# The causal mask of 64-frame chunks, folded into the score product of a fused MLA, GLA and MoE layer

## The chip, the core and the metric

The kernel runs on one core of a Trainium2 chip. The metric is the device time of one execution in microseconds (us), as a median of several runs.

## What is computed

One layer of a streaming encoder trunk is applied to 512 frames of a new stream (the prompt) and to 32 next frames of a running stream (the sample) with 256 past frames in a cache. The layer has a latent attention (MLA, 8 heads), a gated linear attention (GLA), gates and an output projection, then a mixture of 32 experts of which each frame uses two. The part that the change touches is the attention's scores and their mask:

```python
def attend_block(qn, qp, q_pos, k_nope, k_pe, v, k_pos):
    scale = 1.0 / math.sqrt(NOPE_DIM + ROPE_DIM)
    s = (jnp.einsum("bqhd,bkhd->bhqk", qn, k_nope) + jnp.einsum("bqhr,bkr->bhqk", qp, k_pe)).astype(jnp.float32) * scale
    allowed = (k_pos[None, :] // CHUNK) <= (q_pos[:, None] // CHUNK)
    s = jnp.where(allowed[None, None], s, -jnp.inf)
    p = jax.nn.softmax(s, axis=-1).astype(v.dtype)
    return jnp.einsum("bhqk,bkhd->bqhd", p, v)
```

CHUNK is 64: a frame sees its own chunk of 64 frames and all earlier ones. A query's or key's 96 channels are 64 without position (`NOPE_DIM`) and 32 rotated ones (`ROPE_DIM`).

## The kernel before

Five engines run their own instruction lists and meet at semaphores; the order of each list is written out by hand. The program runs once through these stages: norm and transposition of the frames; projections (`product`, line 1062), each a 128-column tile of a weight times all 544 frames, in three products of split operands; attention; GLA; branches and output projection; routing; 32 experts with their weights streamed from memory, 2 MB at a time (`load_expert`, line 824); and the sum of each frame's two experts. The sync queue issues the loads in order. Its first expert loads wait for the last branch projection and its merge, since their buffers lie where the mixers' tiles lay.

**Operands of the scores.** `qT[:, h, :]` holds head h's queries, channels on partitions. ScalarE writes all 128 partitions of it from the projection, scaled and negated (line 1780); partitions 96 to 127 hold the swapped rotary half for the moment. On VectorE `rotate` (lines 2169 to 2179) multiplies partitions 64 to 95 and 96 to 127 with cosines and sines from `cst` and adds the two products into partitions 64 to 95 (lines 2172, 2173, 2176). So `qT` has 96 rows of use. `kcat[n][:, a, :]` holds the keys of one head of a pair: ScalarE copies 64 channels from the key projection (line 1793), VectorE the 32 rotated ones, common to all heads, once for both buffers (line 2214). VectorE runs the eight rotations in a row, and only then the softmax's first instruction.

**Attention** goes through 40 units: 4 head pairs, 5 query tiles (four of 128 prompt frames, one of 32 sample frames), 2 heads. For unit u, TensorE runs `scores(u)` (line 1185, two hardware instructions each), then a third of a later projection tile as filling (line 1062), then the transposition of unit u-2's probabilities (line 1202), and every other unit the product with the values (line 1216). `scores(u)` waits for the exponentials of unit u-2, since it writes the same PSUM bank. VectorE takes the row minimum of a score tile (line 2226; the scores are negated), ScalarE the exponential with the row sum (line 1806), VectorE normalises (lines 2232, 2234).

**The mask.** A prompt tile of 128 queries sees all keys up to its own 128; within these last 128, the first 64 queries must not see the last 64 keys. A second matmul into the same PSUM tile adds 1e30 there: `qlow` (one row, ones for the first 64 queries) times `khigh` (one row, 1e30 for the last 64 keys), both bfloat16 (line 1189). It runs for the 32 units of prompt tiles; the 8 of sample tiles need none, and there the score matmul ends the group itself. VectorE sets the two rows with four memsets at the program's start (lines 2120 to 2123).

Of the kernel before, what the change touches and what calls it, by code (L numbers as in the profile page):

```python
# [25 lines left out]
BF16 = mybir.dt.bfloat16  # L26
# [3 lines left out]
P = 128  # L30
D = 1024
SEQ, DEC, PAST = 512, 32, 256
TOK = SEQ + DEC
# [4 lines left out]
EPS = 1e-6  # L38
HEADS, Q_LORA, KV_LORA, NOPE, ROPE, VD = 8, 256, 128, 64, 32, 64
QK = NOPE + ROPE  # L40
ATT_SCALE = float(1.0 / np.sqrt(QK))
GH, DK, DV, RANK = 4, 128, 256, 16
SUB = 32
# [11 lines left out]
BIG = 1e30  # L55
# [32 lines left out]
def shape_constants():  # L88
    c = np.zeros((P, NCONST), np.float32)

    def put(name, a):
        at, n = CONST_AT[name]
        c[:, at:at + n] = a

    r = np.arange(P)
    put("ident", np.eye(P))
    put("tri16", (r[:, None] <= r[None, :]) / 16.0)
    put("causal", r[None, :] <= r[:, None])
    put("before", r[:, None] < r[None, :])
    half = ROPE // 2  # L100
    inv = np.float32(10000.0) ** (-np.arange(half, dtype=np.float32) / np.float32(half))
    pos = np.concatenate([np.arange(SEQ), PAST + np.arange(DEC)]).astype(np.float32)
    ang = (pos[None, :] * inv[:, None].astype(np.float32)).astype(np.float32)
    rope = np.zeros((P, TOK), np.float32)
    rope[64:80] = rope[80:96] = np.cos(ang)
    rope[96:112], rope[112:128] = -np.sin(ang), np.sin(ang)
    put("rope", rope)
    put("iota4", np.arange(GROUPS) - 64.0)
    put("iota32", np.arange(NE) * 1.0)
    put("over_base", NMAIN - SLOTS - np.arange(NE) * float(SLOTS))  # L110
    put("round", np.full(NE, ROUND))
    put("blocks", np.arange(NOVER) * float(SLOTS))
    put("neg_lane", -1.0 * np.arange(SLOTS))
    put("iota_blk", ROUND + np.arange(NBLK) * float(SLOTS))
    put("token", r[:, None] + P * np.arange(NT) - float(VACANT))
    put("half", 1.0 * (r[:, None] >= SLOTS))
    return c
# [175 lines left out]
def _build(nc, t, ctx):  # L293
# [22 lines left out]
    R = Region(BASE)  # L316
# [3 lines left out]
    mean128 = R("mean128", [P, P])  # L320
    ones = R("ones", [P, P])
    eps_col = R("eps_col", [P, 1])
    qlow = R("qlow", [1, P], BF16)
    khigh = R("khigh", [1, P], BF16)
    before_b = R("before_b", [P, P], BF16)
    ones_b = R("ones_b", [P, P], BF16)
    shift_b = R("shift_b", [1, NE], BF16)
# [38 lines left out]
    qT = A("qT", [P, HEADS, TOK])  # L366
    KC = A.at
    kcat = [A(f"kcat{n}", [P, 2, KEYS]) for n in range(2)]
# [131 lines left out]
    def con(name, rows=P):  # L500
        at, n = CONST_AT[name]
        return cst[0:rows, at:at + n]
# [3 lines left out]
    bank = ctx.enter_context(nc.psum_tensor("bank", [P, 4, 512], F32))  # L506
# [53 lines left out]
    q_ready = sem("q_ready")  # L560
# [5 lines left out]
    scores_ready = sem("scores_ready")  # L566
# [442 lines left out]
    def _(pe):  # L1009
# [71 lines left out]
        for i in range(NT):  # L1081
            r = ROWS[i]
# [3 lines left out]
            for k in range(KD):  # L1086
                at = (k % 4) * P
                mm = pe.transpose(bank[:, 2 * (i % 2) + k // 4, at:at + r], xn[i % 2][0:r, k * P:(k + 1) * P], ident[0:r, 0:r])
# [5 lines left out]
        for n, (w, r) in enumerate(((whi[0], hT_hi), (wlo[0], hT_hi), (whi[0], hT_lo))):  # L1094
# [4 lines left out]
            for half in range(2):  # L1099
# [4 lines left out]
                for k in range(KD):  # L1104
                    mm = pe.matmul(proj[:, taken[1], half, 0:HALF], w[:, k * P:(k + 1) * P], r[:, k, half * HALF:(half + 1) * HALF],
                                   start=(n == k == 0), stop=(n == 2 and k == KD - 1))
# [11 lines left out]
        for i in range(NT):  # L1118
            r = ROWS[i]
# [3 lines left out]
            mm = pe.matmul(bank[0:r, 2, lat_col(1, i):lat_col(1, i) + 1], kvs[:, tok], mean128[:, 0:1], start=True, stop=True)  # L1123
# [5 lines left out]
        for n in (1, 0):  # L1129
            for i in range(NT):  # L1130
                r = ROWS[i]
                mm = pe.transpose(lat_row(n)[:, i * P:i * P + r], lat[0:r, lat_col(n, i):lat_col(n, i) + 1].to_broadcast([r, P]),
                                  ident[0:r, 0:r])
# [5 lines left out]
        for b in range(4):  # L1139
            mm = pe.transpose(bank[:, 0, b * P:(b + 1) * P], caches[:, b // 2, b % 2, :], ident)  # L1140
# [18 lines left out]
        for b in range(7):  # L1159
            o, slot = take("V", b)  # L1160
            r = P if b < 6 else DEC
# [10 lines left out]
        def scores(u):  # L1172
            hp, i, a = UNITS[u]
            h = 2 * hp + a
            r, q0, k0, n = unit_shape(i)
            if i == 0 and a == 0:
                ko = OUT_INDEX["K", hp]
                pe.wait_ge(proj_read[ko % 2], ko // 2 + 1)
                pe.wait_ge(q_ready, h + 2)
            if u == 0:  # L1180
                pe.wait_ge(kcat_pe, 1)
                pe.wait_ge(out_copied, 1)
            if u >= 2:
                pe.wait_ge(exp_done, u - 1)
            mm = pe.matmul(bank[0:r, u % 2, 0:n], qT[0:QK, h, q0:q0 + r], kcat[hp % 2][0:QK, a, k0:k0 + n],  # L1185
                           start=True, stop=(i == 4))
            if i < 4:

                mm = pe.matmul(bank[0:r, u % 2, n - P:n], qlow[0:1, :], khigh[0:1, :], start=False, stop=True)  # L1189
            mm.then_inc(scores_ready, 1)  # L1190

        def key_blocks(i):
            return [(b, P, b) for b in range(i + 1)] if i < 4 else [(0, P, 4), (1, P, 5), (2, DEC, 6)]
# [155 lines left out]
        for c in range(NT):  # L1349
# [17 lines left out]
            for n in range(8):  # L1367
                h = n // 2
                out = proj[:, slot, n // 4, (n % 4) * P:(n % 4) * P + L]
                mm = pe.matmul(out, vtok[0:L, c, n * P:(n + 1) * P], attT[0:L, h, 0:L], start=True, stop=(c == 0))  # L1370
                if c:
                    mm = pe.matmul(out, S_st[:, h, (n % 2) * P:(n % 2 + 1) * P], exQ1[:, h, :], start=False, stop=True)
# [41 lines left out]
        for h in range(GH):  # L1414
            for j in range(2):
                mm = pe.matmul(bank[:, 1, h * DEC:(h + 1) * DEC], mean256[:, :], osq_d[:, 2 * h + j, :], start=(j == 0), stop=(j == 1))
# [75 lines left out]
        for i in range(NT):  # L1492
            r = ROWS[i]
            mm = pe.matmul(totals, ones_b[0:r, :], picks[0:r, i, :], start=False, stop=(i == NT - 1))
# [106 lines left out]
        with pe.If(n_more > 0):  # L1601
            pe.wait_ge(yo_ready, NE - 2)
            with pe.Fori(0, NOVER) as b:
                with pe.If(b < n_more):
                    pe.wait_ge(more_x, b * 16 + 16)
                    for k in range(KD):
                        mm = pe.transpose(bank[:, k // 4, (k % 4) * P:(k % 4 + 1) * P], turned(xsb2)[:, k, :], ident)
# [490 lines left out]
    def _(dve):  # L2098
        step = Steps(dve, dve_seq)
        v = nc.vector  # L2100
# [16 lines left out]
        v.memset(S_smp[:, 0:2, :], 0.0).then_inc(root_set, 1)  # L2117
        v.memset(mean256[:, :], 1.0 / 256)
        v.memset(mean128[:, :], 1.0 / 128)
        v.memset(qlow[0:1, 0:64], 1.0)  # L2120
        v.memset(qlow[0:1, 64:P], 0.0)
        v.memset(khigh[0:1, 0:64], 0.0)
        v.memset(khigh[0:1, 64:P], BIG)
        v.memset(w_rt[:, :, GROUPS + NE:], 0.0)
        v.memset(caches[:, 1, :, 0:64], 0.0)
        v.memset(caches[:, 1, :, 96:P], 0.0)
# [39 lines left out]
        v.tensor_tensor(halves(glr3[32:32 + RANK, :]), ps[0:RANK], halves(glr3[0:RANK, :]).bitcast(F32), ALU.subtract)\  # L2166
            .then_inc(proj_read[o % 2], 1)

        def rotate(src, outs, done):

            step.settle()
            step(v.tensor_tensor(rtmp[64:96, 0, :], src[64:96], con("rope")[64:96], ALU.mult))
            step(v.tensor_tensor(rtmp[64:96, 1, :], src[96:128], con("rope")[96:128], ALU.mult))
            step.settle()
            for dst, c0, n in outs:
                last = v.tensor_tensor(dst, rtmp[64:96, 0, c0:c0 + n], rtmp[64:96, 1, c0:c0 + n], ALU.add)
            last.then_inc(done, 1)
            dve.wait_ge(done, rotated[done.name])
            rotated[done.name] += 1
# [31 lines left out]
        dve.wait_ge(cqn_ready, 1)  # L2211
        for n in range(2):
            for a in range(2):
                last = v.tensor_copy(kcat[n][64:96, a, :], kpeA[64:96, :])
        last.then_inc(kcat_pe, 1)
        for h in range(HEADS):
            o = OUT_INDEX["uq", h]
            dve.wait_ge(proj_read[o % 2], o // 2 + 1)
            rotate(qT[:, h, :], ((qT[64:96, h, :], 0, TOK),), q_ready)


        def maximum(u):
# [483 lines left out]
```

## Time and profile before

| | us |
|---|---|
| median of three runs | 1103.74 |
| lowest and highest | 1100.39, 1105.07 |
| span of the profiled execution | 1101.6 |
| TensorE busy in it | 1004.5 |
| VectorE busy | 390.0 |
| ScalarE busy | 281.0 |
| GpSimd busy | 218.9 |

The span is the time from the first to the last instruction of one execution under the profiler; that execution has no other time of its own, and its span lies among the three runs' times. Busy time counts an engine's own work, not waits. TensorE is listed twice, as PE (matmuls) and PEld (loads of the stationary operand, which run beside matmuls). The ends of matmuls are modelled, so the distance from one start to the next says more than a duration. The chain is the work that ended last, followed back from the end.

### The profile page before, as it was taken

To read this page: it belongs to the slowest core of one execution; us is meant where nothing else is said; L and a number is where in the kernel's file an instruction comes from. 1 tells how busy PE (TensorE), PEld (TensorE's weight loads), DVE (VectorE), ACT (ScalarE), POOL (GpSimd) and SP (SyncE) were. 2 spreads that over 40 slices of the span, in tenths; PEclk is the share of its full clock that TensorE was granted. 3 is DMA by queue.
4 is the path that set the end of the run, shared out by engine and by line. 5 is a ranking of instruction groups with operands and counts; after the bars stand their busy time and mean duration, and the time that the engine had idled before them with its cause. 6 is when DMAs were issued, how large, how long until landed. Compare 5 with 4: busy or idle time off the path is not lost.

```text
span 1101.6 us, 15368 instructions
## 1 busy us (share of the span) xinstructions
PE 1004.5 (91%) x6369; PEld 696.1 (63%) x6369; DVE 390.0 (35%) x732; ACT 281.0 (26%) x456; POOL 218.9 (20%) x126
## 2 busy tenths in 40 slices
PE   8999999989999999999999899988787779877895
PEld 6996778869998799999997333333333433333232
DVE  7246333342786583322445211211101111111027
ACT  5435444455465452222215000000000000000012
POOL 0331121203221453443220011111001110011000
PEclk9999999999999999999999999988898899899898
DMA  9332512113211133343386999999999999999994
GB/s 232 79 90 77 180 41 58 39 39 96 58 41 49 48 97 86 116 130 96 124 364 245 373 424 427 425 425 426 429 427 427 428 426 429 429 426 425 423 412 152
DMA packets 108943, 267.57 MB, mean 243 GB/s; under 512 B 21821, under 2 KB 88797, under 8 KB 95666
## 3 DMA queue, kind: packets, MB, share of 16 engines
q1 hardware_dynamic: 104178, 258.06, 61.1%
q0 software_dynamic: 4704, 8.64, 2.1%
q8 instruction: 46, 0.75, 0.3%
q14 instruction: 15, 0.12, 0.0%
HBM read 256.12 MB, written 18.17 MB: 249 GB/s over the span
## 4 chain that ended last, share of the span: by engine, by line
PE 38%; DMA 26%; DVE 4%; issue 2%; ACT 1%; SPq 0%; DVEq 0%; POOLq 0%; ACTq 0%
DMA we<-in_w_exp_up 24%; PE proj L1062 18%; PE proj L1543 11%; PE proj L1559 3%; DMA zc<-expert_out 1%; PE bank L1389 1%; PE bank L1439 1%; DMA expert_out<-yo,sidx 1%; PE bank L1569 1%; PE proj L1345 1%; DVE x_rows L2637 1%; DVE xsT L2564 1%; ACT ex L1890 1%; PE proj L1545 0%; DVE x_rows L2644 0%
## 5 line engine op out<-in xcount | busy, mean ns | idle before, releaser
L1543 PE MATMUL proj<-we,xsT 128*64 128x512 f32 x512 | 249.1, 644 | 69.6 <-DMA we<-in_w_exp_up 61.5
L1545 PE MATMUL proj<-we,xsT 128*64 128x512 f32 x512 | 249.5, 644 | 0.0
L916 POOL TENSOR_TENSOR wlo<-raw,whi 128x1024 fp32r<-128x1024 f32 x68 | 156.2, 2298 | 382.1 <-PE proj L1062 358.9
L1543 PEld LDWEIGHTS proj<-we,xsT 128*64 128x64 f32 x512 | 73.2, 149 | 209.4 <-issue 193.4
L1062 PE MATMUL proj<-hT_hi,whi 128*128 128x272 f32 x688 | 146.4, 294 | 0.2 <-ACT grs L1824 0.2
L1062 PE MATMUL proj<-hT_hi,wlo 128*128 128x272 f32 x688 | 144.7, 292 | 0.0
L1062 PE MATMUL proj<-hT_lo,whi 128*128 128x272 f32 x688 | 144.5, 292 | 0.0
L2556 DVE TENSOR_TENSOR hg<-hg,proj 64x512 f32<-64x512 f32 x32 | 22.1, 690 | 309.1 <-ACT hg L2062 295.9
L2062 ACT ACTIVATE hg<-proj 64x512 f32<-64x512 f32 x30 | 17.7, 590 | 424.0 <-PE proj L1545 424.0
L1559 PE MATMUL proj<-we,hT 128*64 128x512 f32 x256 | 115.2, 592 | 2.0 <-DVE hT L2559 1.1
L1560 PE MATMUL proj<-we,hT 128*64 128x512 f32 x256 | 115.2, 593 | 0.0
L1062 PEld LDWEIGHTS proj<-hT_hi,whi 128*128 128x128 f32 x688 | 109.0, 190 | 3.1 <-issue 0.9
L1062 PEld LDWEIGHTS proj<-hT_lo,whi 128*128 128x128 f32 x688 | 109.1, 190 | 1.6 <-issue 0.9
L1062 PEld LDWEIGHTS proj<-hT_hi,wlo 128*128 128x128 f32 x688 | 108.6, 191 | 1.6 <-issue 0.9
L954 POOL DMA_INDIRECT expert_out<-yo,sidx x30 | 29.8, 994 | 388.1 <-DVE sidx L2576 388.1
L1708 ACT CAST whi<-raw 128x1024 fp32r<-128x1024 f32 x70 | 69.7, 997 | 111.3 <-PE proj L1062 103.7
L1559 PEld LDWEIGHTS proj<-we,hT 128*64 128x64 f32 x256 | 34.8, 137 | 69.7 <-issue 67.9
L1545 PEld LDWEIGHTS proj<-we,xsT 128*64 128x64 f32 x512 | 73.1, 148 | 1.2
L2573 DVE COPY yo<-proj 128x512 f32<-128x512 f32 x30 | 20.7, 691 | 66.1 <-PE proj L1560 66.1
L1560 PEld LDWEIGHTS proj<-we,hT 128*64 128x64 f32 x256 | 34.8, 137 | 0.7
L2226 DVE TENSOR_REDUCE stat<-bank 128x1 f32<-128x128 f32 (+4 forms) x40 | 19.2, 482 | 45.1 <-PE bank L1189 39.5
L1185 PE MATMUL bank<-kcat,qT 96*128 96x128 f32 (+4 forms) x80 | 30.0, 456 | 0.4 <-ACT kcat L1793 0.4
(372 smaller groups left out, 1407.6 us busy)
## 6 DMA issues: line engine op xcount, KB each, us to landing
we<-in_w_exp_gate SPq DMA_DIRECT2D x31, 2048.0 KB, 32.1
we<-in_w_exp_up SPq DMA_DIRECT2D x31, 2048.0 KB, 36.5
we<-in_w_exp_down SPq DMA_DIRECT2D x31, 2048.0 KB, 38.8
raw<-in_w_in SPq DMA_DIRECT2D x43, 512.0 KB, 3.8
x_rows<-in_x_prompt SPq DMA_DIRECT2D x8, 512.0 KB, 4.8
raw<-in_w_branch_b SPq DMA_DIRECT2D x8, 512.0 KB, 3.9
raw<-in_w_out SPq DMA_DIRECT2D x8, 512.0 KB, 4.0
zc<-expert_out SPq DMA_DIRECT2D x4, 1024.0 KB, 17.6
```

Source lines behind the costliest of these rows:

```text
L916: nc.gpsimd.tensor_tensor(lo[:, 0:c], raw[n % NRAW][:, 0:c], hi[:, 0:c].bitcast(F32), ALU.subtract).then_inc(w_split, 1)
L954: pool.indirect_dma_start(out=ys[:, :], out_offset=bass.IndirectOffsetOnAxis(ap=sidx[s][:, 0:1], axis=0), in_=yo[:, s, :], in_offset=None, ...
L1062: mm = pe.matmul(proj[:, slot, half, 0:HALF], w[:, at:at + P], r[:, k, half * HALF:(half + 1) * HALF], start=(m == 0), stop=(m == len(term ...
L1185: mm = pe.matmul(bank[0:r, u % 2, 0:n], qT[0:QK, h, q0:q0 + r], kcat[hp % 2][0:QK, a, k0:k0 + n], start=True, stop=(i == 4))
L1543: pe.matmul(proj[0:SLOTS, s, 0, :], xsT[:, k, cols], wg[:, k * FF:(k + 1) * FF], start=(k == 0), stop=(k == KD - 1))
L1545: mm = pe.matmul(proj[64:64 + SLOTS, s, 0, :], xsT[:, k, cols], wu[:, k * FF:(k + 1) * FF], start=(k == 0), stop=(k == KD - 1))
L1559: pe.matmul(proj[0:SLOTS, s, 1, :], hT2[:, s, k, :], wd[:, k * D:k * D + FF], start=(k == 0), stop=(k == 3))
L1560: mm = pe.matmul(proj[64:64 + SLOTS, s, 1, :], hT2[:, s, k, :], wd[:, k * D + FF:(k + 1) * D], start=(k == 0), stop=(k == 3))
L1708: nc.scalar.copy(whi[n % NHIGH][:, 0:c], raw[n % NRAW][:, 0:c]).then_inc(w_high, 1)
L2226: v.tensor_reduce(stat[0:r, 1, u:u + 1], bank[0:r, u % 2, 0:n], AX.X, ALU.min).then_inc(negmax_ready, 1)
L2556: v.tensor_tensor(hg[0:SLOTS, s, :], hg[0:SLOTS, s, :], proj[64:64 + SLOTS, s, 0, :], ALU.mult).then_inc(done, 1)
L2573: v.tensor_copy(yo[:, s, :], proj[:, s, 1, :])
```

## The change

The mask moves into the contraction. Four more rows, 96 to 99, are given to both operands, one for each prompt tile of 128 frames. In row 96 + i a query has 1 if it is in the first half of tile i, a key has 1e30 if it is in the second half of tile i. Their product is 1e30 where query and key are of one tile and the mask applies, and 0 elsewhere. Both patterns stand in rows of the constants' rotary table that were zero, so they come with a load that exists already. VectorE copies the keys' pattern into both buffers of `kcat`, with zeros behind column 544, and each head's queries' pattern into `qT`, once the rotation no longer needs those partitions. The score matmul contracts 100 rows, and `qlow`, `khigh` and their matmul are gone.

```diff
+    late_key = np.arange(SEQ) % P >= P // 2
+    for i in range(SEQ // P):
+        mine = np.arange(SEQ) // P == i
+        rope[KMASK + i, 0:SEQ] = BIG * (mine & late_key)
+        rope[QMASK + i, 0:SEQ] = mine & ~late_key
     put("rope", rope)
...
-            mm = pe.matmul(bank[0:r, u % 2, 0:n], qT[0:QK, h, q0:q0 + r], kcat[hp % 2][0:QK, a, k0:k0 + n],
-                           start=True, stop=(i == 4))
-            if i < 4:
-
-                mm = pe.matmul(bank[0:r, u % 2, n - P:n], qlow[0:1, :], khigh[0:1, :], start=False, stop=True)
-            mm.then_inc(scores_ready, 1)
+            pe.matmul(bank[0:r, u % 2, 0:n], qT[0:QK + TILES, h, q0:q0 + r], kcat[hp % 2][0:QK + TILES, a, k0:k0 + n],
+                      start=True, stop=True).then_inc(scores_ready, 1)
...
-        v.memset(qlow[0:1, 0:64], 1.0)
-        v.memset(qlow[0:1, 64:P], 0.0)
-        v.memset(khigh[0:1, 0:64], 0.0)
-        v.memset(khigh[0:1, 64:P], BIG)
...
-        def rotate(src, outs, done):
+        def rotate(src, outs, done, marks=None):
 
             step.settle()
             step(v.tensor_tensor(rtmp[64:96, 0, :], src[64:96], con("rope")[64:96], ALU.mult))
             step(v.tensor_tensor(rtmp[64:96, 1, :], src[96:128], con("rope")[96:128], ALU.mult))
             step.settle()
+            if marks is not None:
+                v.tensor_copy(marks, con("rope")[QMASK:QMASK + TILES])
...
         for n in range(2):
             for a in range(2):
+                v.memset(kcat[n][QK:QK + TILES, a, TOK:], 0.0)
+                v.tensor_copy(kcat[n][QK:QK + TILES, a, 0:TOK], con("rope")[KMASK:KMASK + TILES])
                 last = v.tensor_copy(kcat[n][64:96, a, :], kpeA[64:96, :])
...
-            rotate(qT[:, h, :], ((qT[64:96, h, :], 0, TOK),), q_ready)
+            rotate(qT[:, h, :], ((qT[64:96, h, :], 0, TOK),), q_ready, qT[QK:QK + TILES, h, :])
```

Here `TILES` is 4, `KMASK` 0 and `QMASK` 32, and `QK` is 96 as before.

How the lists of instructions read at two places. TensorE at the first two units, before (a number behind a name is the buffer's; L1168 is the key projection, L1062 the filling):

```order
L1168 MATMUL proj<-ckvA,w_kv 128x400 x4
L1185 MATMUL bank<-kcat_93,qT 128x128
L1189 MATMUL bank<-khigh,qlow 128x128
L1185 MATMUL bank<-kcat_93,qT 128x128
L1189 MATMUL bank<-khigh,qlow 128x128
L1062 MATMUL proj<-hT_hi,whi_79 128x272 x2
```

And TensorE there in the changed kernel, to the third unit, where lines 1070, 1176 and 1193 are the former 1062, 1168 and 1185:

```order
L1176 MATMUL proj<-ckvA,w_kv 128x400 x4
L1193 MATMUL bank<-kcat_91,qT 128x128 x2
L1070 MATMUL proj<-hT_hi,whi_77 128x272 x2
L1070 MATMUL proj<-hT_lo,whi_77 128x272 x2
L1070 MATMUL proj<-hT_hi,wlo_79 128x272 x2
```

The one-row matmul behind each score product is gone, and the score product itself reports the tile as ready.

VectorE at the end of the last head's rotation, before (L2226 is the softmax's row minimum of units 0 and 1):

```order
L2172 TENSOR_TENSOR rtmp<-qT,cst 32x544
L2173 TENSOR_TENSOR rtmp<-qT,cst 32x544
L2176 TENSOR_TENSOR qT<-rtmp 32x544
L2226 TENSOR_REDUCE stat<-bank 128x1 x2
L2232 RECIPROCAL stat<-stat 128x1
```

And VectorE there in the changed kernel, where L2176 is the new copy, L2178 the sum and L2230 the row minimum:

```order
L2172 TENSOR_TENSOR rtmp<-qT,cst 32x544
L2173 TENSOR_TENSOR rtmp<-qT,cst 32x544
L2176 COPY qT<-cst 4x544
L2178 TENSOR_TENSOR qT<-rtmp 32x544
L2230 TENSOR_REDUCE stat<-bank 128x1 x2
L2236 RECIPROCAL stat<-stat 128x1
```

Each of the eight rotations has one instruction more, and the first row minimum stands behind all eight.

## Rows read from the trace of the kernel before

**Rows 1.** The page's parts 1 and 4: busy engines; the chain by engine.

```profile
PE 1004.5 (91%) x6369; PEld 696.1 (63%) x6369; DVE 390.0 (35%) x732; ACT 281.0 (26%) x456; POOL 218.9 (20%) x126
...
PE 38%; DMA 26%; DVE 4%; issue 2%; ACT 1%; SPq 0%; DVEq 0%; POOLq 0%; ACTq 0%
```

**Rows 2.** Stretches: length; busy PE, PEld, DVE, ACT, POOL (instructions); granted clock; DMA, GB/s.

```profile
97.00:230.00 133.00, 132.76 (x950) 105.36 (x950) 48.56 (x146) 57.92 (x146) 28.28 (x12) 1.00 0.24 70
...
240.15:243.56 3.41, 3.41 (x16) 3.31 (x15) 2.16 (x4) 3.40 (x5) 0.00 (x0) 0.50 0.00 0
243.56:246.97 3.41, 3.41 (x28) 3.35 (x27) 0.68 (x1) 1.93 (x5) 0.00 (x0) 1.00 0.00 0
...
619.02:622.44 3.42, 3.42 (x10) 0.98 (x8) 0.00 (x0) 0.00 (x0) 0.00 (x0) 0.50 0.95 359
```

**Rows 3.** TensorE's waits from 97 to 230 us: total us, times, longest.

```profile
PE bank L1185 <- ACT kcat L1793: 0.4, 1, 0.4
PE proj L1062 <- ACT grs L1824: 0.2, 1, 0.2
```

**Rows 4.** The sync queue's waits, 480 to 720 us.

```profile
SPq L824 <- PE proj L1062: 35.7, 1, 35.7
```

**Rows 5.** The mask's line, then TensorE's timeline: start, us, what, [idle before].

```profile
L1189 PE MATMUL bank<-khigh,qlow x32: 224/225/225, 97.4 to 229.5; 1*128 1x128 bf16 x32
...
93.65 2.95 PE L1168 MATMUL proj<-ckvA,w_kv 128*128 128x400 f32 x8
...
125.40 0.67 PE L1185 MATMUL bank<-kcat,qT 96*32 96x288 f32 x2
126.00 0.40 PE L1062 MATMUL proj<-hT_lo,whi 128*128 128x272 f32 x1
...
181.34 0.81 PE L1185 MATMUL bank<-kcat,qT 96*128 96x384 f32 x2
182.08 0.23 PE L1189 MATMUL bank<-khigh,qlow 1*128 1x128 bf16 x1
182.23 0.39 PE L1062 MATMUL proj<-hT_lo,whi 128*128 128x272 f32 x1
```

**Rows 6.** VectorE's timeline: the rotations' beginning, and what follows their end.

```profile
75.67 0.93 DVE L2172 TENSOR_TENSOR rtmp<-qT,cst 32x544 f32<-32x544 f32 x1 [11.15 <-ACT qT L1780]
76.63 0.72 DVE L2173 TENSOR_TENSOR rtmp<-qT,cst 32x544 f32<-32x544 f32 x1
77.39 0.72 DVE L2176 TENSOR_TENSOR qT<-rtmp 32x544 f32<-32x544 f32 x1
...
98.03 0.29 DVE L2226 TENSOR_REDUCE stat<-bank 128x1 f32<-128x128 f32 x1
```

**Rows 7.** Timeline of ScalarE and TensorE's loads: the first exponential, third score tile.

```profile
98.65 1.28 ACT L1806 ACT_TABLE_LOAD   x1
99.94 0.37 ACT L1806 ACTIVATE prob<-bank,stat 128x128 f32<-128x128 f32 x1
...
100.45 0.30 PEld L1185 LDWEIGHTS bank<-kcat,qT 96*128 96x128 f32 x2 [0.24 <-ACT prob L1806]
```

**Rows 8.** VectorE's timeline: one key copy, two of them, and a longer copy.

```profile
62.50 0.57 DVE L2214 COPY kcat<-kpeA 32x800 f32<-32x800 f32 x1
...
62.50 1.05 DVE L2214 COPY kcat<-kpeA 32x800 f32<-32x800 f32 x2
...
55.40 0.73 DVE L2199 CAST cqn_hi<-cq 128x1088 fp32r<-128x1088 f32 x1 [0.17 <-DVEq L2198]
```

**Rows 9.** Timeline of GpSimd and of VectorE during the rotations.

```profile
80.07 2.54 POOL L916 TENSOR_TENSOR wlo<-raw,whi 128x1024 fp32r<-128x1024 f32 x1 [4.06 <-PE proj L1062]
...
80.39 2.80 DVE L2172 TENSOR_TENSOR rtmp<-qT,cst 32x544 f32<-32x544 f32 x1
```

**Rows 10.** TensorE's timeline: two single waits among the experts' products.

```profile
609.03 0.64 PE L1543 MATMUL proj<-we,xsT 128*64 128x512 f32 x1 [1.38 <-DVE xsT L2564]
...
617.63 0.66 PE L1552 MATMUL bank<-cst,hg 64*128 64x64 f32 x4 [1.50 <-DVE hg L2556]
```

More of the change, by code:

```diff
@@ L40 @@
 QK = NOPE + ROPE
+TILES = SEQ // P
+KMASK, QMASK = 0, 32
 ATT_SCALE = float(1.0 / np.sqrt(QK))
@@ L322, in _build @@
     eps_col = R("eps_col", [P, 1])
-    qlow = R("qlow", [1, P], BF16)
-    khigh = R("khigh", [1, P], BF16)
     before_b = R("before_b", [P, P], BF16)
```

## The prediction

> **What bounds the kernel now.** I read the page's busy shares and its chain first. TensorE is busy for 1004.5 us of the 1101.6 us span, and the chain that ended last is 38% TensorE and 26% DMA [rows 1]: a long front half that TensorE sets, then a stream of expert weights that the DMA engines set. The edit lies in the front half, in attention. The table by stretches shows that stage: from 97 to 230 us TensorE is busy 132.76 of 133.00 us at full granted clock, VectorE 48.56 and ScalarE 57.92 [rows 2]. The list of waits says the same: TensorE waited twice in it, 0.4 and 0.2 us [rows 3]. So a TensorE slot that goes away in attention is time that goes away, as long as nobody else becomes late. Does it reach the end? The sync queue held its first expert loads until TensorE's projections were done, 35.7 us in its longest wait for them [rows 4], so the DMA-bound half starts from a TensorE event and moves with it. I take an early or late microsecond at 240 us as the same microsecond at the end.
>
> **Removed: 32 mask matmuls.** Each is one row by 128 columns, and 32 are listed, 0.225 us long by the model [rows 5]. What counts is the slot, start to next start. At 182.08 a mask starts and the next projection matmul starts at 182.23; the 32 pairs read 0.15 or 0.16, and I take 0.155. Does the slot vanish whole, or does its successor then pay a hand-over that the mask paid before? The sample tile has no mask and answers it: its two score instructions of 288 columns start at 125.40 and the next projection at 126.00, 0.60 us. A masked tile's two of 384 columns start at 181.34 and its mask at 182.08, 0.74 us [rows 5]. The difference, 0.14 us, is about what 192 further columns cost at the 0.84 ns a column of the 128-row products (8 x 400 columns in about 2.7 us of starts, 2.95 with the last one's tail [rows 5]), so the successor of a mask-less tile starts where the mask starts now. 32 x 0.155 = 4.95 us. The first two belong to units 0 and 1, ahead of a wait that I make longer below, so 0.31 us of them is swallowed: **30 x 0.155 = 4.65 us** count.
>
> The Trainium skill (TensorE: Matmul & The Clock Gate, section "Back-to-back issue gap") gives a stream of load-and-matmul pairs about 81 ns a matmul at 128 columns. By that the masks would be worth 30 x 0.081 = 2.4 us, and the sum below would end near +1.2 us. The trace does not agree, with 155 ns a slot.
>
> **Changed: the score product contracts 100 rows instead of 96.** It has the same 80 instructions and columns. The nearest rows are the 96-row scores and the 128-row products above, at nearly the same price a column; 100 lies between them, so nothing. The other bound is a doubling, a rival below.
>
> **Added where it is covered.** VectorE writes four memsets and four 4-row copies into the key tiles. They stand among its key-tile copies, behind which it idles 11.15 us until ScalarE delivers the first query tile [rows 6]. At no more than 0.9 us a pair, 3.6 us fit in that idle time. Without the cover they would go straight on top of the next item. The four memsets removed from the start stand ahead of a wait for the first rows and are worth nothing.
>
> **Added where it is not covered: eight copies of the query marks.** Each head's rotation gets a 4 x 544 copy between its second product and its sum. From 75.67 us VectorE runs the eight rotations without a gap, and the first row minimum of the softmax is queued behind all of them: it starts at 98.03, although its scores were ready before [rows 6]. On ScalarE the first exponential starts at 99.94, right after an activation table load from 98.65 that lasts 1.28 us; TensorE's third score tile waits for this exponential (0.24 us at 100.45) [rows 7]. So the rotations may end 99.94 - (98.03 + 0.29) = **1.6 us** later at no cost; beyond that TensorE waits.
>
> Price of one copy: the trace has no 4-row copy. A 32 x 800 copy lasts 0.57 us; one of 1088 elements a row lasts 0.73 [rows 8]. That is 0.57 ns an element, so 0.42 us for 544. What matters is again start to next start. Two copies of the key part, the same partitions in and out, start so that two of them take 1.05 us from first start to last end: the second starts 0.49 after the first and overlaps it [rows 8]. The rotation's own products change partitions from one to the next, and there the next starts some 0.03 us after the end (76.63 to 77.39, 0.72 long) [rows 6]. The new copy reads partitions 32 to 35 and writes 96 to 99 between instructions that work on 64 to 96, so I take the second pattern: 0.42 + 0.03 = **0.45 us**, 8 x 0.45 = 3.6. The bounds are 0.33 (0.49 scaled to 544 elements) and 0.75 (a two-input operation of the same length).
>
> The Trainium skill (VectorE: DVE Perf Modes, section "Two Vector instructions with no wait between them") says that an instruction whose input or output begins in another group of 32 partitions than the last one's starts only when all earlier ones have finished. By that, too, it is 0.45; without it the copies would cost 0.33. The spacing of the rotation's rows agrees.
>
> GpSimd splits weights twice in this stretch, and a VectorE operation that meets it is stretched from 0.72 to 2.80 us [rows 9]. GpSimd is started by TensorE and does so at the same times; which operation it meets changes, and I add 0.1 us. The exponential is late by 3.6 + 0.1 - 1.6 = **2.1 us**, and TensorE with it. TensorE also arrives there 0.3 us earlier, so it idles about 2.6 us in one piece. Behind it only score tile 2 waits, and everything in TensorE's order after that.
>
> **What the idle piece does to the clock.** In this trace a single TensorE wait of 1.50 us at 617.63 was followed by 0.50 of the granted clock (1.2 GHz) from 619.02; one of 1.38 us at 609.03 was not [rows 2, 10]. 2.6 us are well past both, so I expect one stretch at 1.2 GHz behind it. The stretch at 240.15 lasted 3.41 us and held 16 matmuls where the next 3.41 us at 2.4 GHz held 28 [rows 2]: 3.41 x (1 - 16/28) = **1.5 us** lost in full TensorE work.
>
> **Sum.** -4.65 + 2.1 + 1.5 = **-1.05 us**. The profiled execution's span of 1101.6 becomes 1100.5. Nothing around the span changes; the span lies 2.1 us under the median of the three runs, 1103.74, and inside their 1100.39 to 1105.07. Against that median I forecast **1102.6 us**.
>
> **The rivals.**
> - No fall of the clock: the wait may lie so that the granted clock stays at 2.4 GHz. For it speaks the 1.38 us wait that left it full; against it the 1.50 us wait that did not, and this one is longer than both [rows 10]. -4.65 + 2.1 = -2.55: 1101.2.
> - The marks overlap like the key copies: 8 x 0.33 = 2.6, late by 1.1 us, too short a wait for the clock. -4.65 + 1.1 = -3.55: 1100.2. The change of partitions speaks against it.
> - **Slower: the mask's slot is mostly a hand-over that stays.** Place: score to projection in 30 tiles. If the successor inherits it, only the mask's 128 columns go. At full clock 28 projection matmuls of 272 columns fit in 3.41 us [rows 2], 0.122 each, so 128 columns are 0.057 us: 30 x 0.057 = 1.7, and -1.7 + 2.1 + 1.5 = +1.9: 1105.6. It decides once a removed mask gives back under 3.6 / 30 = 0.12 us. The sample tile's 0.60 us speaks against it.
> - 100 rows cost more than 96, since 96 ends on a group of 32 and 100 does not. Doubled, the scores' 80 instructions with 25,000 columns at 0.84 ns add 21 us: 1124. The 128-row products at the same price speak against it.
> - The change does not do what it says, in that nothing reaches the end, because the expert stream takes up the difference: 1103.7. The sync queue's wait speaks against it.
>
> **How the numbers follow.** Chances: forecast 0.55, no fall of the clock 0.20, overlapping marks 0.08, slot that stays 0.10, nothing reaches the end 0.05, dearer rows 0.02. The range takes in all but the last and part of the two outermost, with the runs' own spread: 1099.0 to 1106.0. A measurement of this kernel can tell 0.5%, 5.5 us, from no change. No gain above reaches it: even all 32 slots, 4.95 us, fall short. Faster 0.03, same 0.93, slower 0.04.
>
> **What would show it.** The mask line's group gone and the score tile's start-to-projection spacing unchanged (0.6 us at 288 columns, 0.74 at 384): the slot is saved whole. Eight copies of 0.42 us in VectorE's rows, the first row minimum near 101.7 instead of 98.03, the first exponential near 102, and a TensorE wait of some 2.6 us before the third score tile, released by ScalarE's exponential. A stretch at 0.50 granted clock within a few microseconds of it. Attention's last product some 1 us earlier than 239. I am wrong if the wait is under 1 us (marks cheaper), if score spacings grow by a tenth (slot stays), or if the score instructions themselves take longer.

## The result, and the profile after

The changed kernel takes 1097.08 us (median of six runs, 1095.23 to 1099.74). Beside it on the same chip the kernel before took 1100.95 (1100.39 to 1105.07). The ratio is 0.9946 (95% interval 0.9927 to 0.9965), a gain of 3.9 to 8.0 us; the two medians alone differ by 3.87. A second comparison gave 0.9949 (0.9926 to 0.9971), from medians of 1097.78 and 1103.64, 5.86 apart. The forecast was 1102.6, its range 1099.0 to 1106.0: the time lies below it, in both comparisons. A gain had been forecast, of about 1 us; it is 3.9 by the first pair of medians and 5.9 by the second.

The page's busy engines and its chain by engine after, as in [rows 1]:

```profile
PE 993.7 (91%) x6337; PEld 689.1 (63%) x6337; DVE 396.4 (36%) x744; ACT 280.9 (26%) x456; POOL 219.1 (20%) x126
...
PE 38%; DMA 26%; DVE 4%; issue 2%; ACT 1%; SPq 0%; DVEq 0%; POOLq 0%; ACTq 0%
```

TensorE has the 32 matmuls less and 10.8 us less to do. VectorE has 12 instructions more and 6.4 us more: four 4-row copies into the keys and eight into the queries; the four memsets only moved.

How much of it falls in attention? I take it from the start of its first score product to the start of the first gate product behind it. The two ends on TensorE's timeline, first of before and then of after (start, us, instruction, idle before it):

```profile
97.01 0.49 PE L1185 MATMUL bank<-kcat,qT 96*128 96x128 f32 x2 [0.40 <-ACT kcat L1793]
...
239.28 1.38 PE L1247 MATMUL bank<-w_g,glr 96*128 96x512 f32 x4 [0.52 <-DVE oa_lo L2245]
```

```profile
97.63 0.71 PE L1193 MATMUL bank<-kcat,qT 100*128 100x128 f32 x4 [0.40 <-ACT kcat L1797]
...
233.94 1.86 PE L1251 MATMUL bank<-w_g,glr 96*128 96x512 f32 x4 [0.52 <-DVE oa_lo L2249]
```

Before it is 142.27 us, after 136.31: **5.96 us less**, which lies inside the measured gain's interval. The same stretches as windows, before, then after, then the piece of after at half clock (columns as in [rows 2]):

```profile
97.01:239.28 142.27, 138.56 (x1008) 108.90 (x1009) 53.42 (x162) 62.25 (x159) 28.43 (x12) 1.00 0.24 69
```

```profile
97.63:233.94 136.31, 129.08 (x977) 108.83 (x977) 58.16 (x168) 62.03 (x159) 28.50 (x12) 0.99 0.25 72
...
104.51:107.92 3.41, 3.41 (x16) 3.23 (x15) 0.29 (x1) 0.77 (x3) 0.00 (x0) 0.50 0.00 0
```

In attention TensorE's busy time falls by 9.48 us, although some of it now runs at half clock; its idle time (length less busy) rises from 3.71 to 7.23. Most of that is one wait, in the list of TensorE's waits of after:

```profile
PE bank L1193 <- ACT prob L1810: 2.9, 1, 2.9
PE bank L1206 <- ACT probT L1820: 1.5, 2, 1.2
```

The two profiled executions lie further apart than the medians, 1101.6 and 1093.4 us of span. Before's had a second stretch at half clock at 390.33, next to one at 383.50; after's has one, at 377.57. That pair is not near the edit, and I count nothing of it. The first expert load still follows TensorE: the sync queue issued it at 545.28 in before and at 538.45 in after.

### The profile page after: what moved, and what is told of

Read it like the earlier page. It is cut to its first block, busy times and chain, and to the rows that moved or that the text cites. A ratio compares the mean times of both kernels' runs of the same rounds, so it can differ in the third digit from the quotient of the medians.

```text
span 1093.4 us, 15316 instructions
## 1 busy us (share of the span) xinstructions
PE 993.7 (91%) x6337; PEld 689.1 (63%) x6337; DVE 396.4 (36%) x744; ACT 280.9 (26%) x456; POOL 219.1 (20%) x126
## 4 chain that ended last, share of the span: by engine, by line
PE 38%; DMA 26%; DVE 4%; issue 2%; ACT 1%; SPq 0%; DVEq 0%; POOLq 0%; ACTq 0%
DMA we<-in_w_exp_up 24%; PE proj L1070 18%; PE proj L1547 11%; PE proj L1563 3%; DMA zc<-expert_out 1%; PE bank L1393 1%; DMA expert_out<-yo,sidx 1%; PE bank L1443 1%; DVE xsT L2568 1%; PE bank L1573 1%; DVE x_rows L2641 1%; PE proj L1349 1%; ACT ex L1894 1%; DVE x_rows L2648 0%; PE proj L1549 0%
## 5 line engine op out<-in xcount | busy, mean ns | idle before, releaser
L2230 DVE TENSOR_REDUCE stat<-bank 128x1 f32<-128x128 f32 (+4 forms) x40 | 19.2, 481 | 38.8 <-PE bank L1193 38.8
L1193 PE MATMUL bank<-kcat,qT 100*128 100x128 f32 (+4 forms) x80 | 30.1, 461 | 3.3 <-ACT prob L1810 2.9
```

Of the source, the lines that this page charges most:

```text
L1193: pe.matmul(bank[0:r, u % 2, 0:n], qT[0:QK + TILES, h, q0:q0 + r], kcat[hp % 2][0:QK + TILES, a, k0:k0 + n], start=True, stop=True).then_i ...
L2230: v.tensor_reduce(stat[0:r, 1, u:u + 1], bank[0:r, u % 2, 0:n], AX.X, ALU.min).then_inc(negmax_ready, 1)
```

## The experiments

The wait, the half clock and the copies came out as forecast (the section on the prediction has them). What did not fit was the masks: the 32 matmuls, at a slot of 0.155 us, should have been worth 4.95 us, and TensorE's busy time in attention fell by twice that. In the rows of a 256-column tile, before:

```profile
141.07 0.70 PE L1185 MATMUL bank<-kcat,qT 96*128 96x256 f32 x2
141.70 0.22 PE L1189 MATMUL bank<-khigh,qlow 1*128 1x128 bf16 x1
141.86 0.52 PE L1062 MATMUL proj<-hT_hi,whi 128*128 128x272 f32 x2
142.21 0.41 PE L1062 MATMUL proj<-hT_lo,whi 128*128 128x272 f32 x2
142.46 0.42 PE L1062 MATMUL proj<-hT_hi,wlo 128*128 128x272 f32 x2
```

and after:

```profile
142.63 0.70 PE L1193 MATMUL bank<-kcat,qT 100*128 100x256 f32 x2
142.98 0.60 PE L1070 MATMUL proj<-hT_hi,whi 128*128 128x272 f32 x2
143.42 0.41 PE L1070 MATMUL proj<-hT_lo,whi 128*128 128x272 f32 x2
143.67 0.41 PE L1070 MATMUL proj<-hT_hi,wlo 128*128 128x272 f32 x2
```

(A row of several instructions starts a new row where the operand changes, so the first pair of filling products after is drawn together with the score's second instruction; only starts are compared.) From the first score start to the second filling row it is 1.14 us before and 0.79 after: **0.35 us saved a tile, not 0.155**. Instruction by instruction, start to start, as means of the 256-column tiles: before, the second score instruction to the mask took 311 ns, the mask to the first filling product 155, that one to the second 230, together 696. After, the second score instruction to the first filling product, and on to the second, takes 343. Undisturbed, a filling product takes 125 ns, and a score instruction of 256 columns 213, at 0.83 ns a column (256, 384 and 512 columns behind a transposition take 220, 326 and 433). For the mask's own 128 columns the prediction's estimate is 57 (one of the 28 products that it counted is a gate product of 512 columns; by 125 ns for 272 columns it is 59). So there were losses of about 98, 98 and 105 ns: ahead of the mask, behind it, and once more one product later. The filling rows show the last to the naked eye: 141.86 to 142.21 is 0.35, and every later pair is 0.25.

What the losses are made of can be read from the loads of the stationary operands (PEld) of the same two tiles, before:

```profile
141.70 0.09 PEld L1189 LDWEIGHTS bank<-khigh,qlow 1*128 1x128 bf16 x1 [0.33 <-issue]
141.86 0.30 PEld L1062 LDWEIGHTS proj<-hT_hi,whi 128*128 128x128 f32 x2
142.09 0.31 PEld L1062 LDWEIGHTS proj<-hT_lo,whi 128*128 128x128 f32 x2
```

and after:

```profile
142.63 0.30 PEld L1193 LDWEIGHTS bank<-kcat,qT 100*128 100x128 f32 x2
142.95 0.41 PEld L1070 LDWEIGHTS proj<-hT_hi,whi 128*128 128x128 f32 x2
```

After, the filling's first load starts at 142.95, together with the second score instruction: it runs beside it, and the filling then goes on without a loss. Before, the mask's load starts only with the mask itself, 0.31 us behind the second score instruction's start, about 0.1 us after its 213 ns are over, and the filling's first load likewise only with the filling, at 141.86. So around the mask a load does not run beside the product in front of it. It starts after a **gap** of about 0.1 us, and its own product has to stand still for it. Where nothing else holds them, two loads of 128 float32 columns start 107 to 109 ns apart, which is the third loss of 105 to within a few ns: it stands behind the first filling product's recorded start, but it is that product's uncovered load.

**Theory D** (where the expectations use that letter, this is meant): TensorE loses time when it goes from a product that uses the whole array to one that uses only a part of it, or back, about 0.1 us a loss. How few rows or columns count as a part is for the experiments. A mask makes two such changes and three losses: two gaps, and the uncovered load of the filling (the mask's own bfloat16 load is too short to be told apart). The rivals: every separate accumulation costs such a slot, whatever its shape; the change of data type costs it (scores and filling are float32, the mask bfloat16); or the gain comes from something else in the edit, and the mask inside the contraction has a price of its own that hides part of it.

### The mask taken out of the kernel before

```diff
-                           start=True, stop=(i == 4))
-            if i < 4:
-                mm = pe.matmul(bank[0:r, u % 2, n - P:n], qlow[0:1, :], khigh[0:1, :], start=False, stop=True)
+                           start=True, stop=True)
```

> The kernel before with the mask matmul left out (no mask at all) and the contraction still 96 rows; no marks, no wait in front of the third score tile. Theory D: TensorE loses about 0.1 us at each change between a product that fills the whole array and one that fills a part of it, and a one-row mask causes three such losses: score to mask, mask to first filling product, first to second. By D the second score instruction of a 256-column tile is followed by the second filling product 0.34 us later (before: 0.70), and the time falls by about 32 x 0.35 = 11 us less a microsecond of waits at attention's end: 1090 to 1092. Rival K: it is the step from 96 to 100 rows, which reach the last quarter of the array, that took the losses away; with 96 rows they stay as in the sample tile (0.54 us), and the time falls by 5 us to about 1096. Rival T: it is the change of type, bfloat16 between float32 products; here it says the same as D.

Measured: 1093.28 us against 1104.28, ratio 0.9907 (0.9878 to 0.9935). Attention takes 132.56 us, 9.71 less than before. Its window:

```profile
97.20:229.76 132.56, 127.51 (x976) 107.38 (x977) 54.56 (x162) 62.05 (x159) 28.50 (x12) 1.00 0.25 74
```

Busy time is 11.05 us less, 32 x 0.345, and 1.34 come back as longer waits of TensorE (idle 5.05 against 3.71). The saving is the removed instruction's alone: 0.35 us each, with nothing put in its place and the contraction still at 96 rows, so rival K of the expectation is out.

### The mask with 128 rows, with 64 rows, and in float32

Three kernels keep a mask matmul of 128 columns behind each score product and change its shape or type. The BIG of each row is divided by the number of rows. With 128 rows (with 64, the same edit with 64 in place of 128):

```diff
-    qlow = R("qlow", [1, P], BF16)
-    khigh = R("khigh", [1, P], BF16)
+    qlow = R("qlow", [128, P], BF16)
+    khigh = R("khigh", [128, P], BF16)
...
-                mm = pe.matmul(bank[0:r, u % 2, n - P:n], qlow[0:1, :], khigh[0:1, :], start=False, stop=True)
+                mm = pe.matmul(bank[0:r, u % 2, n - P:n], qlow[0:128, :], khigh[0:128, :], start=False, stop=True)
```

> The kernel before with the mask matmul kept in bfloat16, but over 128 rows (ones times 1e30/128 in every row) instead of one. D: the mask now fills the array like its neighbours, the three losses go, and a mask costs only its 128 columns, about 0.055 us: 1101 - 32 x 0.30 = about 1091.5 to 1093. Rival T (bfloat16 between float32 products is what costs): nothing changes, 1101. Rival K says as D or nothing, since the scores keep 96 rows: it is told apart by the run without a mask.

> The kernel before with the bfloat16 mask over 64 rows, half of the array. D: a half is still another division of the array than the neighbours', so the losses stay: 1101, mask slot 0.155 us. If the loss depends on how few rows there are, it is halved or gone: 1092 to 1096. Rival T: 1101.

And one row in float32 (the two rows lie in one of 192 and share its 64 zeros):

```diff
-    qlow = R("qlow", [1, P], BF16)
-    khigh = R("khigh", [1, P], BF16)
+    mask_rows = R("mask_rows", [1, 192])
+    qlow, khigh = mask_rows[:, 0:P], mask_rows[:, 64:192]
...
-        v.memset(khigh[0:1, 0:64], 0.0)
```

> The kernel before with the one-row mask in float32 instead of bfloat16. D: the three losses stay, and the float32 product takes two instructions of 0.107 us in place of one of 0.053: 32 x 0.16 = 5 us slower, about 1106. Rival T: the type no longer changes, so the losses go and only the longer product stays: 32 x (0.16 - 0.30) = 4.5 us faster, about 1096.5.

The same tile on TensorE's timeline, 128 rows, then 64 rows, then float32:

```profile
139.74 0.70 PE L1185 MATMUL bank<-kcat,qT 96*128 96x256 f32 x2
140.28 0.22 PE L1189 MATMUL bank<-khigh,qlow 128*128 128x128 bf16 x1
140.31 0.50 PE L1062 MATMUL proj<-hT_hi,whi 128*128 128x272 f32 x2
140.65 0.41 PE L1062 MATMUL proj<-hT_lo,whi 128*128 128x272 f32 x2
```

```profile
140.76 0.70 PE L1185 MATMUL bank<-kcat,qT 96*128 96x256 f32 x2
141.39 0.23 PE L1189 MATMUL bank<-khigh,qlow 64*128 64x128 bf16 x1
141.55 0.52 PE L1062 MATMUL proj<-hT_hi,whi 128*128 128x272 f32 x2
141.91 0.41 PE L1062 MATMUL proj<-hT_lo,whi 128*128 128x272 f32 x2
```

```profile
140.75 0.70 PE L1185 MATMUL bank<-kcat,qT 96*128 96x256 f32 x2
141.38 0.48 PE L1189 MATMUL bank<-mask_rows 1*128 1x128 f32 x2
141.80 0.52 PE L1062 MATMUL proj<-hT_lo,whi 128*128 128x272 f32 x2
142.15 0.41 PE L1062 MATMUL proj<-hT_hi,wlo 128*128 128x272 f32 x2
```

| us | first score start to second filling row | attention | time | ratio (95%) |
|---|---|---|---|---|
| one row, bfloat16 (before) | 1.14 | 142.27 | 1104.28 | 1 |
| 64 rows, bfloat16 | 1.15 | 142.34 | 1104.07 | 1.0001 (0.9984 to 1.0019) |
| 128 rows, bfloat16 | 0.91 | 135.46 | 1094.51 | 0.9922 (0.9894 to 0.9950) |
| one row, float32 | 1.40 | 150.24 | 1110.66 | 1.0068 (1.0045 to 1.0092) |
| no mask matmul | 0.79 | 132.56 | 1093.28 | 0.9907 (0.9878 to 0.9935) |

A mask of 128 times as many rows, of the same type and columns, in the same place, is 6.81 us cheaper in attention. That rules out a price of this size for any accumulation as such, and for the change of type: at 128 rows both are still there, and the float32 row, with no change of type, still stands 308 ns behind the second score instruction. It is the part of the array that the instruction takes. 64 rows cost what one row costs, to 0.01 us a tile. Two expectations were off in size, and the loads account for both. The 128-row mask costs 0.11 us a tile above none, not the 0.055 of its columns. The score-to-mask distance is 216 ns, without a loss. The first filling load starts with the mask, at 140.28, and the mask's columns are too short to cover its 107 ns; from the mask to the second filling product it is 240 ns, where the filling's 125 and such a load make 232. And the float32 row cost 8.0 us of attention and 6.4 (by the medians) to 7.5 (by the ratio) of time, not 5: the matmul is then two instructions of about 107 ns each, and between them there are 213. That is a fourth loss, of 106, and again an uncovered load. The four, 97, 106, 93 and 105 ns, are a gap and a load at each of the two changes.

### The query marks moved behind the softmax's start

The other half of the forecast was the 2.1 us wait and the 1.5 us of half clock. Here six of the eight query-mark copies leave the rotations and come one a unit, behind the softmax of that unit; TensorE waits for a head's marks from the second pair on.

```diff
+                if hp:
+                    pe.wait_ge(kcat_pe, h + 1)
...
-            rotate(qT[:, h, :], ((qT[64:96, h, :], 0, TOK),), q_ready, qT[QK:QK + TILES, h, :])
+            rotate(qT[:, h, :], ((qT[64:96, h, :], 0, TOK),), q_ready,
+                   qT[QK:QK + TILES, h, :] if h < 2 else None)
...
+            if 3 <= u < HEADS + 1:
+                v.tensor_copy(qT[QK:QK + TILES, u - 1, :], con("rope")[QMASK:QMASK + TILES]).then_inc(kcat_pe, 1)
```

> The changed kernel with the query marks of heads 2 to 7 copied after the softmax of units 2 to 7, where VectorE has idle time, instead of within the rotations. Theory W: the eight copies are what makes the first row minimum late and TensorE idle, and the idle piece is what lets the clock fall. By W the six copies' 2.7 us leave the rotations, the wait shrinks from 2.9 to about 0.7 us, no stretch of 0.50 follows near 104 us, and the time falls by 2.2 + 1 to 1.5 us against the changed kernel: about 0.991 to 0.992 of the kernel before. Rival: the wait has another cause (the table load, the key copies), and nothing moves: 0.9946.

TensorE's timeline, then one of the late copies on VectorE's, then a window of the place:

```profile
98.58 0.71 PE L1195 MATMUL bank<-kcat,qT 100*128 100x128 f32 x4 [0.40 <-ACT kcat L1799]
...
102.03 0.70 PE L1195 MATMUL bank<-kcat,qT 100*128 100x256 f32 x2 [0.74 <-ACT prob L1812]
...
231.14 1.64 PE L1253 MATMUL bank<-w_g,glr 96*128 96x512 f32 x4 [0.52 <-DVE oa_lo L2252]
```

```profile
106.24 0.43 DVE L2263 COPY qT<-cst 4x544 f32<-4x544 f32 x1
```

```profile
100.00:108.00 8.00, 7.26 (x52) 6.67 (x51) 3.75 (x13) 4.25 (x13) 0.56 (x1) 1.00 0.00 0
```

The third score tile starts 3.45 us after the first, the wait is 0.74 us, and the granted clock is full. Attention takes 132.56 us, to the hundredth what it takes with no mask at all: 100 rows in place of 96 cost TensorE nothing, and the mask is free there. The time is 1093.71 against 1103.64, ratio 0.9903 (0.9882 to 0.9924). This version is faster than both kernels, some 4 us below the changed one, and keeps the mask.

### The marks written twice, and the changed kernel again

To see the price of the wait from the other side, each rotation writes its marks twice. The changed kernel ran beside it.

```diff
             if marks is not None:
+                step(v.tensor_copy(marks, con("rope")[QMASK:QMASK + TILES]))
+                step.settle()
                 v.tensor_copy(marks, con("rope")[QMASK:QMASK + TILES])
```

> The changed kernel with each of the eight query-mark copies done twice, one after the other's end. W: 8 x 0.48 = 3.8 us more in front of the first row minimum, the wait grows from 2.9 to about 6.7 us, the time by 3.8 us and up to 1.5 us of clock: 0.998 to 1.000 of the kernel before. Rival (wait of another cause): nothing moves, 0.9946.

> The changed kernel as it is, beside the two that follow: 0.993 to 0.9965 of the kernel before, a TensorE wait of 2.9 us in front of the third score tile and a stretch of 0.50 granted clock within some microseconds of it.

The third score tile with the marks twice, and a piece of the half-clock stretch around it:

```profile
105.55 1.22 PE L1193 MATMUL bank<-kcat,qT 100*128 100x256 f32 x2 [6.53 <-ACT prob L1810]
...
104.00:107.00 3.00, 1.45 (x4) 1.27 (x5) 1.81 (x6) 0.81 (x4) 0.00 (x0) 0.50 0.00 0
```

and with the marks once, in the second measurement of the changed kernel:

```profile
104.08 1.22 PE L1193 MATMUL bank<-kcat,qT 100*128 100x256 f32 x2 [2.90 <-ACT prob L1810]
```

The second copies lengthen the wait by 3.6 us, 0.45 each, and the clock is at half for 6.8 us in place of 3.4, of which a good half lies inside the wait. In the second measurement of the changed kernel the fall comes as the wait ends, at 104.02, and its attention takes 136.53. With the marks twice it takes 140.17, 3.64 more, and the median is 2.4 more (1100.16 and 1097.78; ratio to before 0.9973, 0.9949 to 0.9996). The direction and the wait are as expected, and the time grows less than attention; the runs are too few to say whether that is spread.

### The sample tile with 128 queries

If theory D holds for columns too, then the sample tile, which I had taken as the tile without a hand-over, has losses of its own behind it, because it has 32 stationary columns. On the version with late marks its score product is given 128:

```diff
+            if i == 4:
+                q0, r = TOK - P, P
```

> The kernel with the late marks, in which the score product of the 8 sample tiles takes 128 query columns (the last 96 prompt frames with the 32 sample frames) instead of 32; the softmax then reads other frames' rows there, so the sample's attention is left wrong. Theory D, on columns: 32 stationary columns fill a quarter of the array, so in the kernels so far the sample tile loses 0.1 us behind its second instruction and 0.1 us behind the first filling product (0.34 and 0.23 us start to start). With 128 columns both go: second instruction to second filling product 0.37 us instead of 0.57, in the 6 units that have filling; attention some 1 us shorter. Rival: the losses come from the sample tile's 288 moving columns or from its place in the order; the spacings stay 0.34 and 0.23 us.

The sample tile of the version with late marks, 32 columns, and of this one:

```profile
120.83 0.67 PE L1195 MATMUL bank<-kcat,qT 100*32 100x288 f32 x2
121.43 0.52 PE L1070 MATMUL proj<-hT_hi,wlo 128*128 128x272 f32 x2
121.79 0.41 PE L1070 MATMUL proj<-hT_hi,whi 128*128 128x272 f32 x2
```

```profile
120.89 0.65 PE L1197 MATMUL bank<-kcat,qT 100*128 100x288 f32 x2
121.17 0.63 PE L1070 MATMUL proj<-hT_hi,wlo 128*128 128x272 f32 x2
121.64 0.41 PE L1070 MATMUL proj<-hT_hi,whi 128*128 128x272 f32 x2
```

From the first score start to the second filling row it is 0.96 us with 32 columns and 0.75 with 128: 0.21 us. Four times as many queries take less time. Another 0.09 us is gained ahead of the tile: from the last transposition to the first score instruction it was 0.20 us and is 0.11. That makes 0.31 us in a tile that follows a transposition. A sample tile that follows a product with the values gains 0.12 only, since the gap in front of it stays, and its first load, now of 128 columns, stays uncovered.

The reason is that the product with the values has 64 stationary columns (`128*64` in its rows), and 64 bring the loss too, in every kernel here. Before, the score tile at 181.34 [rows 5] follows a transposition, of 128 rows and columns; this one, of the same 384 columns, follows a product with the values:

```profile
185.01 0.91 PE L1185 MATMUL bank<-kcat,qT 96*128 96x384 f32 x2
```

From its first instruction to the second it is 427 ns, and 325 at 181.34: one uncovered load.

Six sample tiles have filling, three of each kind, so 1.29 us; TensorE's busy time in attention fell by 1.33 and attention by 1.23 (231.14 - 98.58 against 131.33). The time is 1091.22, from two runs, with an interval (0.9779 to 0.9994 of before) too wide to tell it from the version with late marks.

## Why the prediction was wrong

**The step that failed** is the answer to "does the slot vanish whole, or does its successor then pay a hand-over". The prediction read the sample tile and concluded that "the successor of a mask-less tile starts where the mask starts now". It does not: without the mask, the second filling product comes 0.35 us earlier than with it. The removed mask gave back its slot, the gap ahead of it and the uncovered load behind it, 0.155 + 0.1 + 0.1 = 0.35 us. The term that stood at -4.65 is -11.05 in busy time, and 1.34 less than that where other waits take some back, so -9.71. The level that the forecast started from adds to the distance in the first comparison only: 1103.74 from three runs, where six gave 1100.95. In the second it was 1103.64, and the time was below the range as well.

The row on which the step rested had the answer against it, had I asked why the sample tile should be a fair stand-in. In [rows 5] its form is 96*32: 32 stationary columns. It was the one tile without a mask, but with its 32 columns it carried the losses under study as well, so with and without mask looked alike. My test of it, that 0.14 us between the tiles is about 192 columns, only showed that both had the same gap. A second sign was the distance behind: I measured up to the mask's first successor and no further, and [rows 5] was cut there. One row on, two filling products take 0.36 us where later ones take 0.25.

The Trainium skill has a rule that fits, on a page that I had not used (TensorEngine Tiling (Array Packing), section "Key Properties"): changing the tiling mode drains TensorE. It gives no price, and it does not say that a matmul of few rows among others brings such a change. The traces agree with the rule in that a gap of about 0.1 us stands at each change; that the gap is this drain, they do not show. On top of it comes the uncovered load. The rule that I had cited instead, the 81 ns spacing of a steady stream (TensorE: Matmul & The Clock Gate, section "Back-to-back issue gap"), erred to the same side: the mask was worth 350 ns.

**The rival "the slot is mostly a hand-over that stays"** was the right question with the wrong sign. There was a hand-over, and it was larger than the slot; but it came with the mask and went with it. Its opposite was not worked out: with the slot's own 0.155 - 0.057 = 0.1 us paid once more by a neighbour, the sum is -1.05 - 3.0 = -4.05, and paid twice more -7.05, or 1099.7 and 1096.7 against the median of 1103.74. The second case was outside the range.

**The wait: right.** Late by 2.1 us was forecast. The third score tile starts 5.62 us after the first, where it was 3.44: 2.18. The wait of 2.92 stands where I had 2.6. The copy of the marks on VectorE's timeline after:

```profile
76.30 0.92 DVE L2172 TENSOR_TENSOR rtmp<-qT,cst 32x544 f32<-32x544 f32 x1 [7.76 <-ACT qT L1784]
77.24 0.72 DVE L2173 TENSOR_TENSOR rtmp<-qT,cst 32x544 f32<-32x544 f32 x1
78.00 0.44 DVE L2176 COPY qT<-cst 4x544 f32<-4x544 f32 x1
78.45 0.72 DVE L2178 TENSOR_TENSOR qT<-rtmp 32x544 f32<-32x544 f32 x1
...
80.70 2.69 DVE L2176 COPY qT<-cst 4x544 f32<-4x544 f32 x1
```

0.44 us long, the next one 0.45 after its start: the sum's 0.45, and not the 0.33 of overlapping copies. The Trainium skill's rule on a change of partition group (VectorE: DVE Perf Modes, section "Two Vector instructions with no wait between them") holds here. The first row also has the idle time ahead of the rotations at 7.76 us, 11.15 before: the copies and memsets for the keys went into it, **at no cost, as forecast**.

**The clock: right.** One stretch at 0.50 of the granted clock, 1.2 GHz, 3.41 us long, begins 1.3 us after the third score tile's start. Busy time is 129.08 with it and 127.51 without it: 1.57 us for the forecast 1.5. With late marks the wait is 0.74 us and the clock does not fall, so the fall goes with the long wait; the prediction's first rival, a long wait without a fall, did not come.

**100 rows at the price of 96, and the change reaching the end: right.** The whole, from the runs: -9.71 + 2.18 + 1.57 = -5.96, by which attention is shorter from the one trace to the other; the medians of the times, 3.87 and 5.86 apart, agree with it within their spread.

## What to carry to other kernels

Look at the shape of every matmul between two large ones: a product of 64 rows or fewer, or of 64 columns or fewer, in a stream that fills the array can cost several times its own length, and most of that stands in its neighbours. Folding it into a product that runs anyway, or padding it to the whole array, is worth more than its rows say; measure from the start ahead of it to the second start behind it. And what the folding needs (here eight small copies) should not stand ahead of the first instruction that others wait for: moving six of them shortened attention by another 3.75 us (136.31 to 132.56).

## What the runs showed of the hardware

- At each change between a product of the whole array and one of a part of it, TensorE's next load starts about 0.1 us after the columns of the product in front are through (gaps of 93 to 98 ns, with 0.83 ns for a float32 score column), instead of beside that product, and its own product waits for that load. This holds at 1 and 64 rows alike, and at 32 and 64 columns. 96, 100 and 128 rows do not bring it; no row count between 64 and 96 was tried, and no column count between 64 and 128.
- The uncovered load goes with the columns loaded: about 107 ns for 128 float32 columns (in front of 17 score tiles of before, behind products of 64 columns or of 32 rows), and 27 ns for the sample tile's 32.
- The trace counts both as busy time: of the 11.05 us that the masks held, their columns make up an estimated 32 x 0.057 = 1.8.
- A 4-row copy of VectorE that meets GpSimd's splitting of a weight is stretched as a 32-row operation is in [rows 9]: 2.69 us at 80.70 in place of 0.44, with this instruction of GpSimd from 80.69 on:

```profile
80.69 2.40 POOL L924 TENSOR_TENSOR wlo<-raw,whi 128x1024 fp32r<-128x1024 f32 x1 [4.06 <-PE proj L1070]
```
